# A fused encoder block on eight cores: a unit's eviction moved to directly behind its last product, the forget gate and the first K weights moved into the first stage, one product moved from VectorE to GpSimd

## What was changed

The change has five parts.

- First stage: the products of an own-token chunk and of the two tokens before it become one product of 384 columns (`shift_of`), instead of one of 256 and one of 2.
- First stage: the forget gate (`forget`, its loads, its mask, one product, its stores) is computed there during the last group, and so is the load of K's weights (`load_early`); before, both opened the second stage.
- Second stage: a unit's eviction (`Ea`, with `Ca`, the eviction of the transposed unit) comes directly behind `p7`, ahead of the recurrence's outputs; its squares and sums move to a step of their own (`Qa`, `Qb`).
- Second stage: the weight splits of the V, Q and output gate phases move from the turn that uses them (`w0` to `w3`) to the end of the turn ahead (`v0` to `v3`), piece by piece as TensorE finishes with the old weights (`w_free`).
- Second stage: `kkr * e1x` moves from VectorE (`A3e`) to GpSimd (`A3k`), and zeroing of the state tiles no longer stands ahead of everything.

```diff
+    shift_of = lambda m: P if m in OWNED else 0
+    by_tile = lambda a: a[:, :, :, :, :].rearrange("p b s k n -> p (b s) k n")
...
+        raw = per["adarow"][:, 0:RAW * KT * P].rearrange("p (r k n) -> p r k n", r=RAW, k=KT)
...
+        GATE = uses.index((NGR - 1, FORGET))
...
+                def load_gate():
+
+                    for r in range(MM):
+                        sp.wait_ge(st_stored[r], 16 * len(range(r, GATE + 1, MM)))
+                    sp.wait_ge(xt_done, NT)
+                    sp.dma_start(fz, dr["forget"].rearrange("h (t n) -> (h t) n", n=P)).then_inc(gate_loaded, 16)
+
+                def load_early():
+
+                    sp.wait_ge(w_split, len(CHUNKS))
+                    for k in range(0, KT, 2):
+                        sp.dma_start(per["adarow"][:, k * W:(k + 2) * W].rearrange("p (k n) -> p k n", k=2),
+                                     io["w_in"][k * P:(k + 2) * P, K0:K0 + W].rearrange("(k p) n -> p k n", p=P)
+                                     ).then_inc(early_loaded, 16)
...
+                        if g == 5 and j == 0:
+                            load_early()
+                        if n - 1 == GATE:
+                            load_gate()
                         if j == (5 if g else 6) and g + 2 < NGR:
                             load(g + 2)
...
+                for part, src, c in ((fhi_ready, fhi, 0), (flo_ready, flo, 1)):
+                    sp.wait_ge(part, 1)
+                    sp.dma_start(dr["fneg"][c], src.bitcast(F32)).then_inc(fneg_stored, 16)
+                sp.wait_ge(fneg_stored, 32)
...
+                    if n == GATE + 4:
+
+                        pe.wait_ge(fmask_ready, 1)
+                        pe.wait_ge(ftot_ready, 1)
+                        pe.wait_ge(ut_ready, NT)
+                        pe.matmul(xtb[0][:, 0:1], fmask, fc[:, P - 1:P], start=True, stop=True).then_inc(fpre_done, 1)
+                    blocks = slice(GR - 1, 2 * GR) if m in OWNED else slice(b * GR, b * GR + GR)
+                    out = mmb[n % MM][0:cols(m), shift_of(m) - (P if m in OWNED else 0):shift_of(m) + GTOK]
+                    out = out.rearrange("p (s n) -> p s n", n=P)
                     w = lambda part, k: part[:, k, cols_of(m)]
                     passes = ((whi, uth), (whi, utl), (wlo, uth))
                     for k in range(KT):
                         for a, (wp, up) in enumerate(passes):
-                            mm = pe.matmul(out, w(wp, k), up[:, b, :, k, :], start=(k == 0 and a == 0),
+                            mm = pe.matmul(out, w(wp, k), by_tile(up)[:, blocks, k, :], start=(k == 0 and a == 0),
                                            stop=(k == KT - 1 and a == 2), skip_group_check=True)
-                    if m in OWNED:
-
-                        for k in range(KT):
-                            for a, (wp, up) in enumerate(passes):
-                                mm = pe.matmul(before, w(wp, k), up[:, 1 - b, GR - 1, k, P - 2:P],
-                                               start=(k == 0 and a == 0), stop=(k == KT - 1 and a == 2),
-                                               skip_group_check=True)
                     mm.then_inc(mm_done, 1)
                     if m == turn_at(g) and g + 1 < NGR:
                         turn(g + 1)
...
-                        act.activation(tmp[0:rows, n % 2, 0:1], mmb[n % MM][0:rows, GTOK + 1:GTOK + 2], ACT.Identity, scale=mu)
+                        act.activation(tmp[0:rows, n % 2, 0:1], mmb[n % MM][0:rows, P - 1:P], ACT.Identity, scale=mu)
                     else:
...
-                    act.activation(tmp[0:rows, n % 2, 1:GTOK + 1], mmb[n % MM][0:rows, 0:GTOK], ACT.Identity, scale=mu)
+                    act.activation(tmp[0:rows, n % 2, 1:GTOK + 1], mmb[n % MM][0:rows, at:at + GTOK], ACT.Identity, scale=mu)
                     act.drain()
...
+                    if n == GATE + 2:
+
+                        act.wait_ge(fabs_ready, 1)
+                        act.activation(fe, fe, ACT.Exp, scale=-1.0)
+                        act.drain()
+                        act.activation(fe, fe, ACT.Ln, bias=per["ones"][:, 0:1]).then_inc(fln_ready, 1)
+                    elif n == GATE + 5:
+                        act.wait_ge(fneg_ready, 1)
+                        act.copy(fhi, fneg).then_inc(fhi_ready, 1)
 
...
                                           ALU.subtract).then_inc(ut_ready, 1)
+
+                def forget(step):
+                    if step == 2:
+
+                        dve.wait_ge(gate_loaded, 16)
+                        dve.wait_ge(column_loaded, 32 * NH)
+                        dve.tensor_scalar(fz, fz, fb, None, ALU.add)
+                        dve.drain()
+                        dve.tensor_scalar(fl, fz, -1.0, None, ALU.mult)
+                        dve.drain()
+                        dve.tensor_tensor(fe, fl, fz, ALU.max).then_inc(fabs_ready, 1)
+                        dve.drain()
+                        dve.tensor_scalar(fl, fz, 0.0, None, ALU.min)
+                    elif step == 3:
+
+                        dve.drain()
+                        dve.wait_ge(fln_ready, 1)
+                        dve.tensor_tensor(fl, fl, fe, ALU.subtract)
+                        dve.drain()
+                        dve.tensor_scalar(fl, fl, fv, None, ALU.mult)
+                        dve.drain()
+                        dve.tensor_tensor_scan(fc, per["ones"][:, :], fl, 0.0, ALU.mult, ALU.add).then_inc(ftot_ready, 1)
+                    elif step == 4:
+
+                        dve.tensor_scalar(fo, fv, -1.0, -NEG, ALU.add, ALU.mult)
+                        dve.drain()
+                        dve.wait_ge(fpre_done, 1)
+                        dve.tensor_tensor(fo, fo, xtb[0][:, 0:1], ALU.subtract)
+                        dve.drain()
+                        dve.tensor_scalar(fneg, fc, -1.0, fo, ALU.mult, ALU.add).then_inc(fneg_ready, 1)
+                    elif step == 6:
+                        dve.wait_ge(fhi_ready, 1)
+                        dve.tensor_tensor(flo, fneg, fhi.bitcast(F32), ALU.subtract).then_inc(flo_ready, 1)
 
                 def split(c):
...
         TURN = [("S0", 1), ("A1a", 2), ("S1", 1), ("A3c", 1), ("A3d", 1), ("A1c", 2), ("W2", 1), ("X0", 0), ("A3z", 1),
-                *side("La", "za", "w0", "zb", "p0", "p1", "Nb", "ad0"), *inv("g0", "g1"), ("U0", 0), *side("w1", "zc"),
-                ("A1b", 2), ("A1t", 2), *inv("t0", "t1"), ("D0", 0), *side("w2", "zd"), ("A1u", 2), *side("p2", "p3"),
-                ("A1d", 2), *inv("g2", "g3"), ("A2m", 2), ("A2a", 2), *side("p4", "w3", "ze"), ("X1", 0), ("A2s", 2),
-                *inv("t2", "t3"), ("U1", 0), ("A2f", 2), *side("ad1", "zf"), ("I0", 2), *inv("g4", "g5"), ("A2k", 2),
-                ("A3a", 2), ("A3e", 2), *side("zg"), ("D1", 0), ("A2g", 2), *side("p5", "p6", "Ta"), *inv("t4", "t5"),
-                *side("p7", "Lb"), ("A2v", 2), ("Yv", 0), ("Yu", 0), *inv("g6", "g7"), *side("Ea"), ("A3f", 2), ("PL", 3),
-                ("A2b", 2), ("OUT1", 0), *side("p8", "p9"), *inv("t6", "t7"), *side("ad2", "Tb"), ("OUT2", 0),
-                *inv("g8", "g9"), *side("ad3", "AL", "p10", "p11", "p12"), *inv("t8", "t9"), *side("Na"), ("OUT3", 0),
-                *side("p13", "p14", "p15", "Eb"), *side(*(f"r{n}" for n in range(NROW)))]
+                *side("La", "w0", "p0", "p1", "ad0"), *inv("g0", "g1"), ("U0", 0), *side("w1"),
+                ("A1b", 2), ("A1t", 2), *inv("t0", "t1"), ("D0", 0), *side("w2", "Nb"), ("A1u", 2), *side("p2", "p3"),
+                ("A1d", 2), *inv("g2", "g3"), ("A2a", 2), ("A2m", 2), *side("p4", "w3", "LW"), ("A2s", 2), ("A3x", 2),
+                ("X1", 0), *inv("t2", "t3"), ("U1", 0), ("A2f", 2), *side("ad1"), ("I0", 2), *inv("g4", "g5"),
+                ("A2k", 2), ("A3a", 2), ("A3k", 2), *side("gq"), ("D1", 0), ("A2g", 2), *side("p5", "p6", "Ta"), *inv("t4", "t5"),
+                *side("p7", "Ea", "Lb", "Ca"), ("A2v", 2), ("Yv", 0), ("Yu", 0), ("A3e", 2), ("A3f", 2), *inv("g6", "g7"),
+                ("PL", 3), *side("Qa"), ("A2b", 2), ("OUT1", 0), *side("p8", "p9"), *inv("t6", "t7"), *side("ad2", "Tb"),
+                ("OUT2", 0), *inv("g8", "g9"), *side("ad3", "AL", "Cb", "p10", "v0", "p11", "p12"), *inv("t8", "t9"),
+                *side("v1", "Na"), ("OUT3", 0), *side("p13", "p14", "v2", "p15", "Eb", "Qb", "v3"),
+                *side(*(f"r{n}" for n in range(NROW)))]
 
         def run(front, back, beside):
...
+        def split_at(step, j):
+
+            n = 2 * j if step[0] == "w" else 2 * j + 2
+            if n not in phase_of or (n == 0) != (step[0] == "w"):
+                return None
+            return phase_of[n], 2 * int(step[1])
...
-                load_raw(0)
                 load_u(0)
                 load_u(1)
-                sp.dma_start(fz, dr["forget"].rearrange("h (t n) -> (h t) n", n=P)).then_inc(small_loaded, 16)
-                for h in range(NH):
-                    rows = slice(h * NT, (h + 1) * NT)
```

(93 more changed lines are left out.)

112 lines of the change are left out of this document (32 added, 80 removed).

## The program it belongs to

```python
u = rmsnorm(h, norm1_g) * (1.0 + scale1) + shift1
p = u @ w_in                              # RWKV columns, then q, k, v, og, f of FoX
prev = jnp.pad(p, ((0, 0), (1, 0), (0, 0)))[:, :-1]
p = p + (prev - p) * mu_shift             # RWKV columns only
...
kk = kk / jnp.maximum(jnp.linalg.norm(kk, axis=-1, keepdims=True), 1e-12)
k = k * (1.0 + (a - 1.0) * k_a)
S = S * w_t + sa * (kk_t * a_t) + v_t * k_t      # step by step over the tokens
...
qh, kh = head_rmsnorm(q, ...), head_rmsnorm(k, ...)
logf = jax.nn.log_sigmoid(f + b_f)
F = cumsum(logf, axis=1)                  # the forget gate
s = qh @ kh.T * scale + F[q] - F[k]
...
h = h + gate1 * (concatenate([y_rw, y_fx]) @ w_o)
h = h + gate2 * (square(relu(u2 @ w_mlp1)) @ w_mlp2)
return rmsnorm(h, final_g)
```

## Where the time went without the edit

| | before |
|---|---|
| time, median of 3 runs | 1515.23 us (1512.08 to 1591.05) |
| the profiled execution's own time | 1517.95 us |
| its span on the slowest core | 1516.2 us (cores: 1497.6 to 1516.2) |
| TensorE busy with products | 1305.6 us (86%) |
| VectorE, ScalarE, GpSimd busy | 845.4, 574.8, 289.0 us |
| last product of the first stage starts | 352.5 us |
| first product of the second stage | 383.24 us |
| second stage's turns | about 383 to 1130 us |
| median time from issue to landing, `f_uth` and `f_utl` (512 KB each) | 4.9 and 5.9 us |

### One profiled run, no edit

How to read it: one execution, slowest core, us unless ns; L and a number is a source line. 1 busy time by engine, 2 the same in 40 slices (tenths; PEclk the granted TensorE clock), 3 DMA queues, 4 the chain that set the end, 5 groups by cost and what they waited for, 6 DMA issues and landing times. The chain is left out here.

```text
span 1516.2 us, 35032 instructions; the slowest of 8 cores (1497.6 to 1516.2 us)
## 1 busy us (share of the span) xinstructions
PE 1305.6 (86%) x14531; PEld 1139.3 (75%) x14531; DVE 845.4 (56%) x1482; ACT 574.8 (38%) x1352; POOL 289.0 (19%) x336
## 2 busy tenths in 40 slices
PE   3499999993799999998999999898884897899997
PEld 3499999992577777777777777776663676689996
DVE  4544333200577766766566666675655786655554
ACT  1266454311443333434323233331212685344442
POOL 2514421001322222222111111220210141000000
PEclk9999999985799999999999999898987999899999
DMA  7685354204355533432644433333329994275650
GB/s 196 173 245 180 125 193 139 95 26 129 89 169 156 163 104 106 125 118 76 215 132 132 131 100 114 115 90 113 116 98 194 241 208 134 76 240 170 197 192 29
DMA packets 164005, 213.87 MB, mean 141 GB/s; under 512 B 10172, under 2 KB 134102, under 8 KB 162166
## 3 DMA queue, kind: packets, MB, share of 16 engines
q1 hardware_dynamic: 163846, 211.63, 46.9%
HBM read 163.53 MB, written 48.07 MB: 140 GB/s over the span
## 5 line engine op out<-in xcount | busy, mean ns | idle before, releaser
L451 PE MATMUL p_m<-p_uth,p_whi 128*128 128x256 f32 (+2 forms) x688 | 198.7, 289 | 13.9 <-DVE p_utl L557 12.0
L451 PE MATMUL p_m<-p_utl,p_whi 128*128 128x256 f32 (+2 forms) x688 | 197.3, 287 | 0.0
L1192 PE MATMUL r_b<-f_whi,f_uth 128*128 128x512 f32 x288 | 135.8, 472 | 71.3 <-DVE f_wlo L1568 47.7
L451 PE MATMUL p_m<-p_uth,p_wlo 128*128 128x256 f32 (+2 forms) x688 | 197.1, 286 | 0.0
L451 PEld LDWEIGHTS p_m<-p_uth,p_whi 128*128 128x128 f32 (+2 forms) x688 | 126.6, 184 | 16.3 <-DVE p_utl L557 12.1
L1110 PE MATMUL r_b<-r_tm,r_sc 64*64 64x64 f32 x2560 | 104.5, 227 | 30.1 <-DVE r_wm L1474 28.5
L451 PEld LDWEIGHTS p_m<-p_utl,p_whi 128*128 128x128 f32 (+2 forms) x688 | 126.6, 184 | 1.9
L451 PEld LDWEIGHTS p_m<-p_uth,p_wlo 128*128 128x128 f32 (+2 forms) x688 | 126.5, 184 | 1.9
L1192 PEld LDWEIGHTS r_b<-f_whi,f_uth 128*128 128x128 f32 x288 | 57.7, 200 | 92.1 <-issue 67.4
L1110 PEld LDWEIGHTS r_b<-r_tm,r_sc 64*64 64x64 f32 x2560 | 89.8, 139 | 49.0 <-DVE r_wm L1474 39.0
L1308 ACT COPY r_gt<-r_b 128x256 f32<-128x256 f32 x160 | 58.0, 373 | 173.6 <-PE r_b L1110 169.8
(11 more groups left out here) (316 smaller groups left out, 3157.7 us busy)
## 6 DMA issues: line engine op xcount, KB each, us to landing
m_raw<-in_w_mlp SPq DMA_DIRECT2D x32, 1024.0 KB, 5.7
f_uth<-scratch_uh SPq DMA_DIRECT2D x36, 512.0 KB, 4.9
f_utl<-scratch_ul SPq DMA_DIRECT2D x36, 512.0 KB, 5.9
r_adas<-in_w_ada SPq DMA_DIRECT2D x16, 1024.0 KB
scratch_prw<-p_stage SPq DMA_DIRECT2D x77, 128.0 KB, 2.2
p_xs<-in_x SPq DMA_DIRECT2D x8, 1024.0 KB, 8.0
scratch_uh<-p_uth SPq DMA_DIRECT2D x8, 1024.0 KB, 11.0
scratch_ul<-p_utl SPq DMA_DIRECT2D x8, 1024.0 KB, 12.8
```

Of the source, the lines that this page charges most:

```text
L451: mm = pe.matmul(out, w(wp, k), up[:, b, :, k, :], start=(k == 0 and a == 0), stop=(k == KT - 1 and a == 2), skip_group_check=True)
L1192: pe.matmul(fbk[:, :], uth[:, b, k, :], whi[:, k, :], start=(k == 0), stop=False)
```

## On the chip

The edit saved 6.7% of the run time.

The kernel after took 1411.62 us (median of 10 runs, 1402.18 to 1423.11), against 1515.1 us for the kernel before in the same rounds. The ratio is 0.9334, 95% interval 0.93 to 0.9369: 6.7% or some 100 us faster, where 37 us were forecast and 53 us was the far end of the range. In some executions the cores of a die show a lower granted clock and the time is some per cent longer; all ratios here leave those executions out.

What follows compares the result with a forecast made beforehand. TensorE was taken to bound both stages, save at their boundary. Savings of 18 (boundary) + 3 (first turn) + 2 (last group) + 14 (waits) + 2 (GpSimd) = 39 us gave 1476; it said 1478 us, range 1462 to 1498.

Steps and rivals of the forecast that it cites:

- the product moved to GpSimd: Second stage's turns: frees VectorE by under a microsecond a turn, worth about 2 us.
- The boundary: Between the stages: only the tiles of u left to load, second stage's first product at about 365 us, 18 us less.
- The first turn: Second stage's first turn: loses the gate's steps and its splits start early, 3 us saved.
- The first stage's last group: First stage's end: 2-column products (16 us) go, 128 more columns cost time at clock 0.66; 5 us saved, 3 us back.
- The 3 us wait of TensorE for the forget gate: First stage's last group: the gate's product before the third-last unit waits for VectorE's scan, an estimated 3 us back.
- Waits before a unit's first product: Turns: TensorE waits 34.6 us for splits and evictions; half, 17 us, should go, counted as 14.
- as a lower clock: Turns: some of the 17 us removed from waits comes back as other waits or a lower clock, so 14 counted.
- The strongest way to the other side: Inverse's steps 2 us late in 16 turns, GpSimd's product holds scores, 384-column products at half clock: 1517 us; slower: 0.02.

## Looking back

### Why the prediction was wrong

The forecast was 1478 us, with 1462 to 1498 as the range, by a sum of 39 us; the kernel after took 1411.62 us against 1515.1 us. The direction and the verdict of over 2% were right, the size was less than half of what came. **The main cause is in the second stage's turns: they got 78.5 us shorter (742.1 to 663.6 us, median of the cores), of which TensorE's idle time is 49.2 us (75.0 to 25.8), and the rest its time at half clock, which fell from 95.9 to 26.4 us: half of it counts, 34.8 us, or 31.2 us without the idle time that falls at half clock.** The forecast had 19 us for the turns: 3 for the first one, 14 for the waits before a unit's products, 2 for the product moved to GpSimd. What made them shorter is the order of the work: put back alone, the eviction's place adds 26.1 us to them, the queue of VectorE ahead of the inverse 28.0 us and the place of the weight splits 15.7 us.

- **The boundary (18 us forecast): right.** Between the two stages, the first weight split no longer stands behind the forget gate's small loads. TensorE's gap went from 30.6 to 12.4 us on the core that was profiled in the forecast (from 28.5 to 12.6 in the median), and the wait that ends last is now the load of u, as forecast. The first turn, which lost the gate's steps, got 3.0 us shorter, as forecast too: from the stage's first product to the first one of the next turn's units 25.9 us before and 22.9 us after.
- **The first stage's last group (5 us less 3 us forecast): too small.** The 3 us wait of TensorE for the forget gate came as forecast, 3.0 us on every core. But the group's six chunks went from 37.4 to 40.4 us down to 28.8 to 31.7. The granted clock was 0.66 in the middle of them before, and the forecast took it over for the wider products. With 384 columns at 0.17 us apart it was 1.00 in the same place; time at half clock in the six chunks fell from 13.7 to 20.5 us down to 0 to 6.8 us. Before, TensorE's listed busy time was full there too, in products of which half had 2 columns, so a busy share alone did not tell of the clock. Before, the clock fell there 4 or 5 times on each core without any idle stretch of TensorE; after, only around its 3.0 us wait. That the products of 2 columns brought it down was not isolated by a run of its own.
- **Waits before a unit's first product (34.6 us, of which half was expected to go, counted as 14): mis-sized.** They went almost wholly: the idle time before units' products fell from 40.5 to 4.6 us (mean of the eight cores). The eviction directly behind a unit's last product is worth 26.1 us of the turns, 20.3 us of it idle time (with it alone put back the kernel took 1435.98 us), the weight splits ahead of their phase 15.7 us, 10.3 us of it idle time (1431.15 us with them put back). That is 41.8 us against 14.
- **The step that was left out: what stands ahead of the inverse in VectorE's queue, 2 us forecast and 28.0 us measured.** The longest row of TensorE's waits in the turns of before, 28.5 us for the inverse's operand, was left out of the sum, and the change was priced only by the product moved to GpSimd ("under a microsecond a turn", 2 us). All idle time before the inverse's products fell from 30.8 to 15.2 us (mean of the eight cores). Three edits shorten the queue there, and they add up. The largest, the first product of the features (`A3x` in the diff) moved forward, is named neither in the list of the five changes nor in the forecast: it is worth 13.9 us of the turns (1424.48 us with it back), GpSimd's product 8.2, the later copy of the transposed unit 4.1. With all three back the turns are 28.0 us longer and the kernel took 1446.39 us. The first product gained more than its place: it took 1.79 us (median of 16) beside a GpSimd product of 1.29 us and takes 0.69 us where it stands now; put back alone, it took 1.80 us again.

```profile
L1425 DVE SCALAR_TENSOR_TENSOR r_bt<-r_ta,r_kkr x16: 679/1790/1803, 399.1 to 1020.1; 128x512 f32<-128x512 f32 x16
```

```profile
L1504 DVE SCALAR_TENSOR_TENSOR r_bt<-r_ta,r_kkr x16: 691/692/1099, 364.7 to 930.2; 128x512 f32<-128x512 f32 x16
```

These are the same product's rows before and after (ns min/median/max). The Trainium skill says in "SBUF — State Buffer", section "Who interferes with whom", that VectorE and GpSimd share one port pair, and that whoever has it holds it for a whole instruction; 1.79 us beside GpSimd's product and 0.69 us away from it agree with that.

- **The clock: taken with the wrong sign.** The forecast let a part of the gain come back "as a lower clock". It was the other way: before, two idle stretches (1.5 and 1.05 us in one turn) stood close together in a turn, and behind 64 of 96 such pairs the clock fell to half (0.68 from 513 to 517 us); with the stretches gone it stayed at 1.00 for whole hundreds of microseconds. That this is a cause and not a companion is shown by a run that only gave TensorE more to do: 12 needless transposes a turn in the first of the two stretches, on the kernel before. The time at half clock fell from 95.9 to 51.1 us and the kernel took 0.9918 of the time of before (0.9888 to 0.9948). Where only a stretch of 1.05 us was left in a turn of that kernel, half clock followed in 0 of 56 times, where one of 1.78 us was left in 24 of 48. The Trainium skill's page "TensorE: Matmul & The Clock Gate", section "A second HAM failure mode: psum-queue depth-cycling", describes short idle times between groups of products that are enough to make the clock swing; this trace agrees, at 1.5 and 1.05 us. Its section "HAM oscillation — how this bites in real kernels" prices throttled time at half its length; here the turns less idle time less half of the half-clock time give 619 to 627 us for before, after and the seven kernels with parts of the change put back, all with the same work, which agrees.
- **The strongest way to the other side** (the new order makes the inverse late, GpSimd's product holds the scores, the wide products run at half clock) weighed nothing against the gain: the inverse's products wait less than before, the scores waited 0.9 us in all turns together (mean of the eight cores), and the wide products ran at half clock for 0 to 6.8 us.

The eviction, VectorE's queue (the three edits) and the splits put back one by one add 26.1, 28.0 and 15.7 us, 69.8 of the 78.5. With eviction and queue back together (1472.56 us) they add 60.3 instead of 54.1, and 60.3 + 15.7 = 76.0. The rest, 2 to 3 us, fits the first turn: it is 2.1 us shorter than before (23.8 against 25.9 us) with eviction and queue back too. The gate's steps were not put back alone.

### What to carry to other kernels

Sum all of the limiting engine's idle time in a stage (here 75 us) before pricing a change, and ask of each row of the list which instructions stand ahead of its releaser in that engine's queue: a reordering is worth what it takes out of that queue, not only the wait that it is named for. Where a short idle stretch recurs and the granted clock dips behind it, add half of the dip to the stretch: here 49 us of idle time had another 31 us behind them. And if an idle stretch can't be removed, needless products laid into it can still pay, as they did here by 12 us.

### What the runs showed of the hardware that was not expected

- Whether half clock followed an idle stretch of TensorE went by the stretch's length. Counted in the turns of all ten kernels' traces, eight cores each, for stretches with no other of 0.6 us or more within 6 us, and half clock that began within 6.5 us:

| idle stretch | times | followed by half clock |
|---|---|---|
| 0.6 to 1.2 us | 420 | 22 |
| 1.2 to 1.6 us | 294 | 31 |
| 1.6 to 2.0 us | 162 | 98 |
| 2.0 to 3.2 us | 37 | 37 |
| over 3.2 us | 112 | 112 |
| 1.5 us and then about 1 us, close together | 90 | 55 |

- More work made the kernel faster: 21 us of added transposes (16 turns x 12 x 0.11 us), 12 us less time.
- A VectorE product of 128x512 beside a GpSimd product takes 1.79 us instead of 0.69. With the kkr product on GpSimd, one of VectorE's state products takes up to 1.43 us instead of 0.42, and the move still gained 8 us of the turns.
- In the first stage's last chunks the clock of before fell 4 or 5 times on each core with no idle stretch of TensorE at all, where half of the products had 2 columns; with one product of 384 columns in place of each pair it fell at most once, around the 3.0 us wait. A run that changes only this was not made.
- The half-clock time that is left in the turns of after (26.4 us) is not without idle stretches: some 4 us of it are the rest of a fall at the boundary, and each of the 31 falls that begin in the turns, on the eight cores, came within 8 us behind a stretch of 1.5 us or more. To take these stretches away was not tried.
- Besides full and half clock, a third value was granted: 0.81, for 163 us behind the turns, on two cores of one die in two of the ten profiles (cores 6 and 7 with GpSimd's product put back, cores 4 and 5 with VectorE's queue put back), which made those cores 17 to 20 us longer. TensorE was busy all of that time, as it was on other cores that kept 1.00. Why was not tried.
